# A decoder layer's squared-ReLU MLP: one more pair of k in the seven-product form, two sums in one operation, and half of a row norm on ScalarE and GpSimd

**Trace summary.** One profiled execution on the slowest core, in us unless ns is written; L12 is line 12 of the kernel. 1 busy time (PEld: TensorE's weight loads), 2 busy tenths in 40 slices (PEclk: granted clock), 3 DMA queues, 4 the chain that ended last, 5 costly groups with the idle time before them and its releaser, 6 DMA issues.

```text
span 397.4 us, 5675 instructions
## 1 busy us (share of the span) xinstructions
PE 389.5 (98%) x2112; PEld 333.8 (84%) x2112; DVE 338.2 (85%) x443; ACT 254.5 (64%) x339; POOL 75.2 (19%) x73
## 2 busy tenths in 40 slices
PE   8999999999999999999999999999999999999993
PEld 5888888888988888889988888888888888888882
DVE  3699595899989786969666788999999999999977
ACT  5767478756554638546643677787788877777720
POOL 2049400037870205000005201000000000000001
PEclk9999999999999999999999999999999999999998
DMA  8997737743656281563434347777777767776002
GB/s 281 381 351 261 256 116 254 250 171 112 223 194 212 66 301 60 211 208 132 191 145 174 106 173 256 251 247 233 219 195 223 224 228 232 222 230 222 25 0 106
DMA packets 24737, 78.91 MB, mean 199 GB/s; under 512 B 1702, under 2 KB 3078, under 8 KB 20614
## 3 DMA queue, kind: packets, MB, share of 16 engines
q1 hardware_dynamic: 22592, 75.24, 54.0%
q0 software_dynamic: 1728, 3.15, 4.7%
q10 hardware_dynamic: 390, 0.17, 0.2%
HBM read 77.50 MB, written 1.05 MB: 198 GB/s over the span
## 4 chain that ended last, share of the span: by engine, by line
PE 95%; DMA 2%; DVE 2%; issue 0%; SPq 0%; ACT 0%; DVEq 0%
PE bank L1590 17%; PE bank L1591 17%; PE bank L1592 17%; PE bank L1993 13%; PE bank L1664 11%; PE bank L2000 7%; PE bank L1668 6%; DMA raw<-in_lead 2%; PE bank L1816 2%; PE bank L1596 1%; PE bank L1770 1%; DVE X L1569 1%; PE bank L1803 0%; DVE stats L1557 0%; PE bank L1869 0%; PE bank L1921 0%
## 5 line engine op out<-in xcount | busy, mean ns | idle before, releaser
L1028 DVE TENSOR_TENSOR w_lo<-raw,w_hi 128x2048 fp32r<-128x2048 f32 x30 | 71.0, 2371 | 10.9 <-ACT w_hi L615 10.8
L615 ACT CAST w_hi<-raw 128x2048 fp32r<-128x2048 f32 x32 | 60.7, 1912 | 15.7 <-PE bank L1592 14.3
L1993 PE MATMUL bank<-actA,w_hi 128*128 128x512 f32 x224 | 55.4, 390 | 0.0
L1993 PEld LDWEIGHTS bank<-actA,w_hi 128*128 128x128 f32 x224 | 42.0, 188 | 8.7
L1590 PE MATMUL bank<-w_hi,actB 128*128 128x512 f32 x108 | 42.9, 398 | 0.0
L1591 PE MATMUL bank<-w_lo,actB 128*128 128x512 f32 x108 | 42.2, 391 | 0.0
L1592 PE MATMUL bank<-w_hi,actB 128*128 128x512 f32 x108 | 42.1, 390 | 0.0
L1590 PE MATMUL bank<-w_hi,actA 128*128 128x512 f32 x96 | 37.9, 395 | 0.0
L1592 PE MATMUL bank<-w_hi,actA 128*128 128x512 f32 x96 | 37.4, 390 | 0.0
L1591 PE MATMUL bank<-w_lo,actA 128*128 128x512 f32 x96 | 37.4, 390 | 0.0
L1664 PE MATMUL bank<-actA,w_hi 128*128 128x512 f32 x140 | 34.4, 392 | 0.2 <-ACT w_hi L639 0.2
(11 more groups left out here) (249 smaller groups left out, 873.6 us busy)
## 6 DMA issues: line engine op xcount, KB each, us to landing
raw<-in_w_ff SPq DMA_DIRECT2D x32, 1024.0 KB, 5.3
raw<-in_w_in SPq DMA_DIRECT2D x10, 1024.0 KB, 6.7
raw<-in_w_xkv SPq DMA_DIRECT2D x8, 1024.0 KB, 5.1
raw<-in_w_mix_o SPq DMA_DIRECT2D x4, 1024.0 KB, 4.9
raw<-in_w_xq SPq DMA_DIRECT2D x4, 1024.0 KB, 5.1
raw<-in_w_xo SPq DMA_DIRECT2D x4, 1024.0 KB, 6.1
raw<-in_w_ff POOLq DMA_DIRECT2D x12, 256.0 KB, 5.4
raw<-in_lead SPq DMA_DIRECT2D x6, 384.0 KB, 6.0
```

Of the source, the lines that this page charges most:

```text
L615: act.copy(dst, half_view(u)).then_inc(hi_done, 1)
L1028: dve.tensor_tensor(dst, half_view(u), hi_part.bitcast(f32), ALU.subtract).then_inc(lo_done, 1)
L1993: pe.matmul(b[:, :].rearrange("p (h s) -> p h s", h=2), hi[:, k, m * P:(m + 1) * P], actA[:, :, k, :], start=k == 0, stop=False, skip_grou ...
```

**Timings so far.**

| what | before |
|---|---|
| time, median of 3 runs | 398.6 us (398.34 to 399.25) |
| the profiled execution, its own time | 399.23 us |
| its span | 397.4 us |
| busy: PE, DVE, ACT, POOL | 98%, 85%, 64%, 19% |
| granted TensorE clock over the span | 0.996 |
| PE, DVE, ACT busy in 345 to 360 us (15.00 us) | 15.00, 14.83, 12.54 us |
| PE, DVE, ACT busy in 385 to 397.4 us (12.40 us) | 5.91, 8.59, 0.00 us |
| DVE, one low part: 128x2048, 128x1536, 128x896, 128x512 | 2.29, 1.75, 1.08, 0.69 us |
| DVE, one sum of 128x512; the norm's two 128x512 operations | 0.69; 0.75 and 0.74 us |
| ACT, ReLU and Square of one pair | 0.65 and 0.63 us |
| last DVE operation of the kernel ends | 394.9 us |

**Task.**

```python
def _layer_norm(x, g, b):
    xf = x.astype(jnp.float32)
    mu = jnp.mean(xf, axis=-1, keepdims=True)
    var = jnp.mean(jnp.square(xf - mu), axis=-1, keepdims=True)
    return ((xf - mu) * lax.rsqrt(var + LN_EPS) * g + b).astype(x.dtype)

def _sq_relu_mlp(h, w_ff1, w_ff2):
    return jnp.square(jax.nn.relu(h @ w_ff1)) @ w_ff2

ff = _sq_relu_mlp(x, w_ff1[l], w_ff2[l])
x = _layer_norm(DEEPNORM_ALPHA * x + ff, ln3_g[l], ln3_b[l])
```

**Patch.**

- One of the two plain pairs at the end becomes a seven-product pair: 2 plain, 13 of seven products, 1 plain, where it was 2, 12 and 2.
- The second and the third sum of the weights, two VectorE operations of 512 columns, become one of 1024 columns that reads the first sum twice. One sign changes with it, so product P4 is held with the opposite sign, and the two plain pairs at the front multiply negated copies of two hidden blocks for it (`negative_high`, `negative_low`).
- The banks and the order of the seed and of the products at the front change. In ScalarE's loop the Square comes behind `down_high`, and the high parts of the hidden block come behind the second `empty`.
- The last pair in the seven-product form runs with no hidden block between its products. The low part of the last weights is cut in two and comes behind the low parts of that pair's sums.
- In the last norm, rows 128 to 255, columns 512 to 1023: ScalarE scales and shifts them, GpSimd multiplies by gamma and adds beta, ScalarE starts the store. VectorE keeps the other three quarters.

```diff
-KINDS = "CCSSSSSSSSSSSSLL"
+KINDS = "CCSSSSSSSSSSSSSL"
 S_PAIRS = [q for q in range(PAIRS) if KINDS[q] == "S"]
 S_A = {"A11": 0, "A22": 1, "A12": 2, "S3": 3, "S1": 4, "S2": 5, "S4": 6}
-C_A = {"A21": 0, "A11": 1, "A22": 2, "A12": 3, "D1": 4, "D2": 5}
+C_A = {"A21": 0, "A11": 1, "A22": 2, "A12": 3, "D1": 4, "D2": 5, "-A21": 0, "-A22": 1}
 N_RAW_A = {"S": 3, "C": 4, "L": 4}
 N_A = {"S": 7, "C": 6, "L": 4}
 RAW_B = {"B11": 0, "B22": 1, "B21": 2, "B12": 3, "T3": 3}
-SUM_B = {"T1": 4, "T2": 5, "T4": 6}
+SUM_B = {"T2": 4, "T1": 5, "T4": 6}
 S_PRODUCTS = {"P1": ("A11", "B11"), "P2": ("A12", "B21"), "P3": ("S4", "B22"), "P4": ("A22", "T4"),
               "P5": ("S1", "T1"), "P6": ("S2", "T2"), "P7": ("S3", "T3")}
-C_PRODUCTS = [("P2", "A11", "B11"), ("P2", "A12", "B21"), ("P4", "A21", "B11"), ("P4", "A22", "B21"),
-              ("P5", "A21", "B12"), ("P5", "A22", "B22"), ("P3", "D1", "B12"), ("P3", "D2", "B22")]
+C_PRODUCTS = [("P2", "A11", "B11"), ("P2", "A12", "B21"), ("P5", "A21", "B12"), ("P5", "A22", "B22"),
+              ("P3", "D1", "B12"), ("P3", "D2", "B22"), ("P4", "-A21", "B11"), ("P4", "-A22", "B21")]
 P_BANK = {"P1": 0, "P2": 3, "P3": 2, "P4": 1, "P5": 4, "P6": 5, "P7": 6}
-UP_BANK = [7, 6, 0, 5]
+UP_BANK = [7, 6]
 ORDER = ["P1", "P2", "P7", "P3", "P5", "P6", "P4"]
-LAST_ORDER = ["P1", "P2", "P6", "P5", "P3", "P7", "P4"]
+LAST_ORDER = ["P1", "P2", "P7", "P6", "P5", "P3", "P4"]
...
+        negative = [v.rearrange("p (r b n) -> p r b n", r=2, b=2)
+                    for v in (flatB[:, 3584:4096], shared("probsT", 2048, 2560))]
...
             inverse_root(2, 1, 0)
+            pool.wait_ge(rstd_done, 5)
+            pool.tensor_tensor(crec[:, 1:2], mv[:, 2, 1, 0:1], rstd[:, 2, 1, :], ALU.mult).then_inc(shift_made, 1)
+            pool.wait_ge(shift_made, 1)
+            pool.tensor_scalar(crec[:, 0:1], crec[:, 1:2], -1.0, None, ALU.mult).then_inc(shift_done, 1)
+            right = X[:, 1, 512:1024]
+            pool.wait_ge(ln_in[2], 32)
+            pool.wait_ge(right_scaled, 1)
+            pool.tensor_tensor(right, right, ln3_rows[:, 512:1024], ALU.mult).then_inc(right_by_gamma, 1)
             inverse_root(2, 0, 1)
+            pool.wait_ge(right_by_gamma, 1)
+            pool.tensor_tensor(right, right, ln3_rows[:, D + 512:2 * D], ALU.add).then_inc(right_normed, 1)
...
+            def negative_high(q):
+                wait_out(act, "ht1")
+                act.wait_ge(ln_done, 8)
+                act.mul(negative[q][:, 0], hidden[q][:, 0:512].rearrange("p (m t s) -> p m t s", m=2, t=2)[:, :, 0],
+                        -1.0).then_inc(negative_hi, 1)
...
             empty(2, 0)
+            wait_out(act, "ht0")
             seed_product("P5", X[:, 0, 0:512])
             first_differences_high()
+            negative_high(0)
+            act.wait_ge(difference_made, 1)
+            seed_product("P3", rows_difference)
+            empty(2, 1)
             hidden_high(1)
-            empty(2, 1)
+            negative_high(1)
             down_high(1)
-            for q in range(1, LAST_S):
+            for q in range(1, LAST_S - 1):
                 up_high(q + 3)
-                square(q + 1)
                 empty(q + 2, 0)
                 down_high(q + 1)
+                square(q + 1)
+                empty(q + 2, 1)
+                hidden_high(q + 1)
                 wsum_high(q + 1)
-                hidden_high(q + 1)
-                empty(q + 2, 1)
-            up_high(LAST_S + 3)
-            down_high(LAST_S + 1)
-            empty(LAST_S + 2, 0)
-            square(LAST_S + 1)
-            hidden_high(LAST_S + 1)
+            down_high(LAST_S)
+            empty(PAIRS - 1, 0)
+            square(LAST_S)
+            hidden_high(LAST_S)
+            up_high(PAIRS)
+            empty(PAIRS - 1, 1)
+            wsum_high(LAST_S)
+            square(PAIRS - 1)
+            hidden_high(PAIRS - 1)
             act.wait_ge(wsum_lo, len(S_PAIRS))
             act.wait_ge(product_done, 1)
             act.copy(first_product, bank[P_BANK["P1"]][:, :]).then_inc(p1_copied, 1)
...
+            act.wait_ge(shift_done, 1)
+            act.wait_ge(corner_full, 1)
+            right = X[:, 1, 512:1024]
+            act.activation(right, bank[P_BANK["P2"]][:, :], ACT.Identity, bias=crec[:, 0:1], scale=rstd[:, 2, 1, :])\
+                .then_inc(right_scaled, 1)
+            act.wait_ge(right_normed, 1)
+            act.dma_start(out[P:2 * P, 512:1024], right).then_inc(out_done, 16)
...
-                b11, b22, b21, t3 = [v[:, n * 512:(n + 1) * 512] for n in range(4)]
-                t1, t2, t4 = [sums_w[:, n * 512:(n + 1) * 512] for n in range(3)]
+                b11, t3 = v[:, 0:512], v[:, 1536:2048]
+                b22_b21 = v[:, 512:1536].rearrange("p (b n) -> p b n", b=2)
+                t2 = sums_w[:, 0:512]
+                t1_t4 = sums_w[:, 512:1536].rearrange("p (b n) -> p b n", b=2)
                 dve.wait_ge(t3_in[r % 2], 16 * (r // 2 + 1))
                 if r == 0:
                     wait_full(dve, "cpv3")
                 else:
                     dve.wait_ge(wsum_lo, r)
-                dve.tensor_tensor(t2, t3, b11, ALU.add).then_inc(t2_made, 1)
+                dve.tensor_tensor(t2, t3, b11, ALU.subtract).then_inc(t2_made, 1)
                 dve.wait_ge(t2_made, r + 1)
-                dve.tensor_tensor(t1, t2, b22, ALU.subtract).then_inc(t1_t4_made, 1)
-                dve.tensor_tensor(t4, t2, b21, ALU.add).then_inc(t1_t4_made, 1)
+                dve.tensor_tensor(t1_t4, t2.unsqueeze(1).to_broadcast([P, 2, 512]), b22_b21, ALU.subtract)\
+                    .then_inc(t1_t4_made, 1)
...
+            def negative_low(q):
+                dve.wait_ge(negative_hi, q + 1)
+                dve.scalar_tensor_tensor(negative[q][:, 1],
+                                         hidden[q][:, 0:512].rearrange("p (m t s) -> p m t s", m=2, t=2)[:, :, 0],
+                                         -1.0, negative[q][:, 0].bitcast(f32), ALU.mult, ALU.subtract).then_inc(negative_lo, 1)
...
             hidden_sums(0)
             first_pieces_low()
             hidden_sums(1)
             first_differences_low()
+            negative_low(0)
             hidden_low(1)
+            negative_low(1)
             down_low(1)
             add_halves(2)
-            for q in range(1, LAST_S):
+            for q in range(1, LAST_S - 1):
                 up_low(q + 3)
                 weight_sums(q + 1)
                 hidden_sums(q + 1)
...
                 hidden_low(q + 1)
                 wsum_low(q + 1)
                 add_halves(q + 2)
-            up_low(LAST_S + 3)
-            down_low(LAST_S + 1)
-            hidden_low(LAST_S + 1)
+
+            def last_weights_low(c):
+                dve.wait_ge(up_hi, PAIRS - 1)
+                raw_part, hi_part, lo_part = [v.rearrange("p (m c n) -> p m c n", m=2, c=2)[:, :, c] for v in (
+                    half_view(ff_unit("up", PAIRS)), w_hi[:, 1, 0, :], w_lo[:, 1, 0, :])]
+                dve.tensor_tensor(lo_part, raw_part, hi_part.bitcast(f32), ALU.subtract).then_inc(last_lo, 1)
             def product(name):
                 dve.wait_ge(product_done, LAST_ORDER.index(name) + 1)
                 return bank[P_BANK[name]][:, :]
+            hidden_sums(LAST_S)
+            weight_sums(LAST_S)
+            down_low(LAST_S)
+            hidden_low(LAST_S)
+            add_halves(PAIRS - 1)
+            wsum_low(LAST_S)
+            last_weights_low(1)
+            last_weights_low(0)
             b = product("P2")
             dve.wait_ge(p1_copied, 1)
             dve.tensor_tensor(b, b, first_product, ALU.add).then_inc(corner_done, 1)
-            link(dve.tensor_tensor(sixth_less_first, product("P6"), first_product, ALU.subtract))
-            link(dve.tensor_tensor(with_fifth, product("P5"), sixth_less_first, ALU.add))
+            hidden_low(PAIRS - 1)
+            link(dve.tensor_tensor(first_and_sixth, product("P6"), first_product, ALU.add))
+            link(dve.tensor_tensor(with_fifth, product("P5"), first_and_sixth, ALU.add))
             b = product("P3")
             dve.tensor_tensor(b, b, with_fifth, ALU.add).then_inc(corner_done, 1)
-            add_halves(LAST_S + 2)
-            link(dve.tensor_tensor(with_seventh, product("P7"), sixth_less_first, ALU.add))
+            link(dve.tensor_tensor(with_seventh, product("P7"), first_and_sixth, ALU.add))
             dve.tensor_tensor(bank[P_BANK["P7"]][:, :], product("P5"), with_seventh, ALU.add).then_inc(corner_done, 1)
-            hidden_low(LAST_S + 2)
             b = product("P4")
-            dve.tensor_tensor(b, b, with_seventh, ALU.subtract).then_inc(corner_done, 1)
-
-            def last_norm(t, names, before):
-
-                order = {"P2": 1, "P3": 2, "P7": 3, "P4": 4}
-                banks = [bank[P_BANK[name]] for name in names]
-                for c in sorted(range(2), key=lambda c: order[names[c]]):
-                    dve.wait_ge(corner_full, order[names[c]])
```

(138 more changed lines are left out.)

**Outcome.** Change in run time: +1.6%.

The kernel became slower: 405.26 us (median of 6 runs, 404.91 to 405.53), where the kernel before took 398.69 us in the same comparison (398.34 to 399.25). The ratio is 1.016 with a 95% interval of 1.0149 to 1.0171. The profiled execution took 405.19 us with a span of 403.4 us; the one of before had 399.23 us and 397.4 us, so the spans show 6.0 us of the 6.6 us (the profiled execution of before was the slowest of its six).

A forecast was written before the change was run, and what follows sets the result against it. VectorE was taken to set the end: 3.6 us work, 1.4 idle and 1 to 2 later start, less 2.6 old idle, stated as 3 to 4 us behind the old last operation; forecast 401.8 us, range 398.6 to 403.4.

The forecast's parts named there:

- The idle time before the last pair's hidden sums: In the last turn, VectorE idles 1.4 us, as the hidden sums need ReLU and Square (1.3 us) of just-added halves.
- what follows VectorE's last operation: At the kernel's end, after VectorE's last operation: the prediction's sum had no term for any change there.
- TensorE saves 0.7 us: On TensorE, the change removes one product of three matmuls, 0.7 us, while VectorE sets the end.
- VectorE's turn would go from 10.60 us to about 10.53 us: In the loop, one operation's fixed part saved, under 0.1 us a turn; VectorE's turn stays longer than TensorE's.
- the extra pair brings VectorE 4.9 us more work: Near the end, preparing the extra seven-product pair costs VectorE about 8.4 us where the plain pair took 3.4 us.
- the norm gives back 1.3 us: In the last norm, the quarter moved off VectorE saves it 1.3 us, leaving about 3.6 us more work.
- old idle time of 2.6 us: At the end, VectorE's former idle time, 2.6 us in all, is used up by its added work.
- VectorE would come to the end 1 to 2 us later: From the first turns, ScalarE's hidden high part behind the second empty holds VectorE about 1 us; summed as 1 to 2.

**Why the prediction was right in direction and short in size.**

The main cause of the measured outcome (405.26 us, against 401.8 us predicted, 403.4 us at most): before the change TensorE set the end, with VectorE just keeping up; the change gives VectorE more work there and lets it come there later, and VectorE sets the end. The thirteenth pair in the seven-product form, with the order that it brings to the end of the program, costs 4.0 us: with twelve such pairs and all else of the change kept, the kernel took 401.28 us, with thirteen 405.26 us (and 398.87 against 403.00 us when ScalarE's loop kept its old order). The new order of ScalarE's loop costs 2.3 to 2.4 us: 401.28 against 398.87 us with twelve pairs, 405.26 against 403.00 us with thirteen. All the rest of the change together makes 398.87 us, a ratio of 1.0009 (0.9999 to 1.0018) to the kernel before.

Two steps of the prediction failed, both in size. The idle time before the last pair's hidden sums was put at 1.4 us and measured 2.45 us, because a DMA stood in ScalarE's way that the prediction did not count. And nothing was put down for what follows VectorE's last operation, which took 0.69 us more than before.

Point by point, what had been predicted:

- That TensorE saves 0.7 us and that this doesn't count. Right: it issued three matmuls less and waited 3.6 us more near the end.
- That VectorE's turn would go from 10.60 us to about 10.53 us, still longer than TensorE's 10.35 us. Right: with the change VectorE's turn took 10.53 us in every turn from the third on. Merging two sums of 512 columns into one of 1024 took the pair of steps from 1.21 us to 1.14 us.
- That the extra pair brings VectorE 4.9 us more work, of which the norm gives back 1.3 us and old idle time of 2.6 us swallows part, 1.0 us net. Right: from the hidden sums (before the change, from the operation in their place) to VectorE's last operation it took 23.34 us for 22.31 us, 1.03 us more. Between the kernels with twelve and with thirteen pairs the pair meant 4.8 us more work. The norm gave back a little less, 1.05 us: with all of it on VectorE the same stretch took 24.39 us.
- That VectorE would come to the end 1 to 2 us later, through ScalarE's new order. Right, at the upper edge: 1.98 us. The place named, ScalarE's high parts behind its second emptying of a bank, cost VectorE 1.0 us in the first two turns, just what was said of it. As much again, 1.02 us in the first turn, was a wait that was not named: for Square, which the new order puts behind the high part of the weights.
- That VectorE would stand idle 1.4 us before the last pair's hidden sums, for ReLU and Square. This is the term that was mis-sized most: it was 2.45 us. It counted ScalarE's two operations and not what stood ahead of them in its queue. The extra pair also brings an extra DMA, which adds one weight block onto another, and ScalarE could not make that pair's high part of the weights before the DMA had landed, at 373.24 us instead of 371.3 us. With the weight sums moved into the gap the kernel took 404.62 us; with that DMA left out besides, it took 403.43 us, the gap was gone, and Square ended 1.33 us behind the added halves, so without the DMA about the predicted 1.4 us would have been left. The DMA moves with VectorE, since the load ahead of it starts when VectorE frees a buffer: with ScalarE's loop in its old order VectorE came 2.07 us earlier, the DMA landed earlier too, and the gap was still 2.36 us.
- That nothing changes behind VectorE's last operation. Not said, and wrong by its silence: 3.19 us for 2.50 us. Most of what the moved quarter wins is paid back there: with the norm all on VectorE the kernel took 405.30 us, the same.
- Last, the number did not follow its own sum. The terms (3.6 us of work, 1.4 us idle, 1 to 2 us of later start, less 2.6 us of old idle time) add up to 3.4 to 4.4 us and not to the 3 to 4 us that the prediction gave, and 401.8 us stood for 3.2 us. With the two missed amounts (1.05 and 0.69 us) they give 5.1 to 6.1 us. Measured in the same terms: 3.7 + 2.45 + 1.98 - 2.60, and 0.69 us at the end, 6.2 us; 0.2 us came off ahead of the loop by variation, and the span grew by 6.0 us.

On the moved quarter, the Trainium skill says in "GPSIMD Engine Reference", section "4.1 Engine selection", that GpSimd is about half as fast as VectorE at elementwise operations with two inputs. The trace agrees: 1.26 us for a 128x512 product or sum on GpSimd, 0.69 us for a sum of that size on VectorE. Two such operations in a row, with an inverse root between them, took from 396.69 to 399.72 us, which is what made the quarter late.

On the adding DMA, the Trainium skill gives in "DMA: Bandwidth & Descriptors", section "Anatomy of one DMA", a fit of 2.0 us plus the bytes over 436,000 per us for a DMA issued by GpSimd. For 256 KB that would be an estimate of 2.6 us. Here the 13 adding DMAs took 5.6 us in the median from issue to landing, so the measurement decides: it was about twice that, beside other loads.

What stays open: how the 0.3 us that the merged sums, the front and the moved quarter leave together (398.87 us beside 398.61 us, no clear difference) divide among them. Nor was the thirteenth pair tried without the new order at the end of each engine's program, so the 4.0 us hold both. The front alone cost VectorE 1.14 us of lead (it began turn 1 1.50 us into TensorE's instead of 0.36 us), and this was made good by the shorter turns and one wait of 0.26 us that went away; no run took these apart.

**What to carry to other kernels.**

When two engines run at nearly the same pace through a loop, one of them lives on a lead: read how far it stands behind the other at the loop's start and end, turn by turn, since waits that cost nothing where they happen (2.07 us in the first two turns here) are paid at the end in full (2.3 us here). One more trade of TensorE products for sums was worth nothing here, where VectorE already had the longer turn and, in the last iteration, no later TensorE work hid the preparation. Count the transfers of such a trade, what sets their buffers free, and the queue ahead of each operation, as well as its own work. Work moved off the bottleneck near the end has to be stored, too: here it was ready for its store no earlier than the bottleneck's own last pieces, and most of the gain went into the stores.

**What the runs showed of the hardware that was not expected.**

A DMA that GpSimd issued to add 256 KB onto a block in place took 5.6 us in the median from issue to landing, about as long as the plain loads of four times the size issued by SyncE:

```profile
raw<-in_w_ff SPq DMA_DIRECT2D x32, 1024.0 KB, 5.4
...
raw<-in_w_ff POOLq DMA_DIRECT2D x13, 256.0 KB, 5.6
```

Back to back on VectorE, an operation costs less than its shown duration: sums of 512 columns shown as 0.69 us follow each other every 0.60 to 0.61 us, and one of 1024 columns shown as 1.22 us takes 1.14 us from start to start. Merging two saved 0.07 us, and not the 0.15 us that the shown durations suggest (2 x 0.69 - 1.23 us).
